# The down projection of a feed-forward block as seven products of quarters instead of eight, in two phases

## What was changed

The 512 tokens are cut into two halves, the 1024 output columns into two, and the 2816 hidden features into even and odd tiles. With A for the hidden values and B for the weights, all in quarters, the result is put together from seven products (Winograd's form of Strassen's scheme), each summed over 11 pairs of tiles. The first phase takes four of them: (A11-A21)(B22-B12), S1(B12-B11), S4 B22 and S2 T2, with S1 = A21+A22, S2 = S1-A11, S4 = A12-S2, T2 = B22-B12+B11. The second takes three: A11 B11, A12 B21 and A22(T2-B21). The sums of hidden quarters and of weight quarters are taken on GpSimd; hidden ones of a pair as soon as the pair is there, weight ones when the 1 MB of a pair has arrived. For the second phase half of the weights is loaded a second time. Each finished product is added by VectorE to (or subtracted from) one to four tiles of the residual. Both phases are written out, without loops.

```diff
+NP = FT // 2
+E_BANK = ((4, 5), (6, 7), (0, 1), (2, 3))
+OUT_ORDER = [(0, 1), (2, 1), (1, 1), (3, 1), (0, 0), (1, 0), (2, 0), (3, 0)]
...
+            for x in range(4):
+                for t in range(2):
+                    use(E_BANK[x][t], f"e{x}{t}")
+            for x in range(3):
+                for t in range(2):
+                    use(E_BANK[x][t], f"d{x}{t}")
...
+        def h_quarter(i, j, half):
+            at = i * 2 * T + j * T + half * 256
+            return hff_flat[:, at:at + 256]
...
+        def down_raw(g):
+            return (raw[:, 1, :], raw[:, 0, :], region(R2 + 2048, 2048))[g % 3]
+        def w_block(g, part):
+            b = 2 * ((g + 1) % 2) + part
+            return wring[:, b, :, :].rearrange("p a n -> p (a n)")
+        def h_block(g, part):
+            if g % 3 == 2:
+                return xs[:, part, 0:2, :].rearrange("p k t -> p (k t)")
+            return bs[:, part, g % 3 * 1024:g % 3 * 1024 + 1024]
+        def w_pieces(g):
+            r = down_raw(g)
+            if g < NP:
+                return [(0, 2, r[:, 512:1536]), (2, 1, r[:, 1536:2048]), (3, 1, t2_store(g))]
+            return [(0, 2, r[:, 0:1024]), (2, 1, r[:, 1024:1536])]
+        def pieces_before(g):
+            return 3 * min(g, NP) + 2 * max(g - NP, 0)
+        def h_pieces(g):
+            if g < NP:
+                return [(0, 1, h_quarter(g, 0, 1)), (1, 3, h_sums(g).rearrange("p a n -> p (a n)"))]
+            at = (g - NP) * 2 * T
+            return [(0, 1, h_quarter(g - NP, 0, 0)), (1, 2, hff_flat[:, at + T:at + 2 * T])]
+        def slot_used(eng, g, x):
+            if g in (NP - 2, NP - 1):
+                read(eng, f"e{x}1")
+            elif g < NP:
+                eng.wait_ge(down_used, 4 * g + x + 1)
+            else:
+                eng.wait_ge(down_used, 4 * (NP - 2) + 3 * (g - NP) + x + 1)
...
+            for g in range(2 * NP):
+                if g < 2:
+                    sync.wait_ge(hi_done, U_DOWN - 2 + 2 * g)
+                    sync.wait_ge(lo_done, U_DOWN - 2 + 2 * g)
+                if g >= 3:
+                    sync.wait_ge(dw_lo, pieces_before(g - 2))
+                k = 2 * (g % NP)
+                src = w_dn[:, k:k + 2, :] if g < NP else w_dn[:, k:k + 2, 0:512]
+                n = 2048 if g < NP else 1024
+                sync.dma_start(down_raw(g)[:, 0:n].rearrange("p (k n) -> p k n", k=2), src).then_inc(down_in[g % 3], 16)
...
+            def hidden_sums(i):
+                pool.wait_ge(hff_ready, 2 * i + 2)
+                a11, a21, a12, a22 = (h_quarter(i, j, half) for j in range(2) for half in range(2))
+                s1, s4, s2 = (h_sums(i)[:, n, :] for n in range(3))
+                link(add(s1, a21, a22))
+                sub(a21, a11, a21)
+                link(sub(s2, s1, a11))
+                sub(s4, a12, s2).then_inc(sum_ready, 1)
+            def down_sums(g):
+                r = down_raw(g)
+                b11, b12, b21, b22 = (r[:, n * 512:(n + 1) * 512] for n in range(4))
+                pool.wait_ge(down_in[g % 3], 16 * (g // 3 + 1))
+                link(sub(b21, b12, b11))
+                sub(b12, b22, b12).then_inc(t_ready, 1)
+                if g == 2:
+                    pool.wait_ge(hff_ready, FT)
+                if g >= 3:
+                    pool.wait_ge(h_lo, g - 2)
+                sub(t2_store(g), b22, b21).then_inc(t_ready, 1)
+            def down_last(g):
+                r = down_raw(g)
+                pool.wait_ge(down_in[g % 3], 16 * (g // 3 + 1))
+                sub(r[:, 1024:1536], t2_store(g - NP), r[:, 512:1024]).then_inc(t_ready, 1)
+            for i in range(NP - 1):
+                hidden_sums(i)
+            down_sums(0)
+            down_sums(1)
+            hidden_sums(NP - 1)
+            for g in range(2, NP):
+                down_sums(g)
+            pool.wait_ge(t_ready, 2 * NP)
+            for g in range(NP, 2 * NP):
+                down_last(g)
...
-            def up_round(i, first=False, split=None):
+            def up_round(i, first=False, last=False):
                 for j in range(4):
                     p = read(act, f"f{j}", i)
...
-                    split_next(act, split_hi, i, j)
+                    if not last:
+                        split_hi(act, U_UP + 4 + j, i)
+                    elif j in (0, 2):
+                        down_hi(j // 2)
                     if j < 2:
                         after_drain(act, f"f{j}", i)
                         A_(cv[:, j, :], cv[:, j, :], ACT.Silu).then_inc(gate_ready, 1)
...
+            def down_hi(g):
+                for n, (x, w, src) in enumerate(w_pieces(g)):
+                    if g >= NP and n == 0:
+                        act.wait_ge(down_in[g % 3], 16 * (g // 3 + 1))
+                    elif g >= NP:
+                        act.wait_ge(t_ready, NP + g + 1)
+                    elif n != 1:
+                        act.wait_ge(t_ready, 2 * g + 1 + n // 2)
+                    if g >= 2:
+                        slot_used(act, g - 2, x + w - 1)
+                    A_(w_block(g, 0)[:, x * 512:(x + w) * 512], src, ACT.Copy).then_inc(dw_hi, 1)
+            def hidden_hi(g):
+                if g < NP:
+                    act.wait_ge(sum_ready, g + 1)
+                if g == 2:
+                    read(act, f"f{2 * FT - 1}")
+                if g >= 3:
+                    slot_used(act, g - 3, 3 if g < NP else 2)
+                for x, w, src in h_pieces(g):
+                    ins = A_(h_block(g, 0)[:, x * 256:(x + w) * 256], src, ACT.Copy)
+                ins.then_inc(h_hi, 1)
             up_round(0, first=True)
             with act.Fori(1, FT // 2 - 1) as i:
                 up_round(i)
+            hidden_hi(0)
+            hidden_hi(1)
+            up_round(FT // 2 - 1, last=True)
+            for g in range(2, 2 * NP):
+                hidden_hi(g)
+                down_hi(g)
...
-            def up_round(i):
+            def up_round(i, last=False):
                 for j in range(4):
                     p = read(dve, f"f{j}", i)
                     dve.wait_ge(conv_ready, i * 4 + (j + 1))
...
-                    split_next(dve, split_lo, i, j)
+                    if not last:
+                        split_lo(dve, U_UP + 4 + j, i)
+                    elif j in (1, 3):
+                        down_lo(j // 2)
                     if j >= 2:
                         after_drain(dve, f"f{j}", i)
                         dve.wait_ge(gate_ready, i * 2 + (j - 1))
                         tt(hff_flat[:, bass.ds(i * (2 * T) + (j - 2) * T, T)], cv[:, j - 2, :], o, ALU.mult)\
                             .then_inc(hff_ready, 1)
...
+            def down_lo(g):
+                for n, (x, w, src) in enumerate(w_pieces(g)):
+                    at = slice(x * 512, (x + w) * 512)
+                    dve.wait_ge(dw_hi, pieces_before(g) + n + 1)
+                    tt(w_block(g, 1)[:, at], src, w_block(g, 0)[:, at].bitcast(f32), ALU.subtract).then_inc(dw_lo, 1)
+            def hidden_lo(g):
+                dve.wait_ge(h_hi, g + 1)
+                for x, w, src in h_pieces(g):
+                    at = slice(x * 256, (x + w) * 256)
+                    ins = tt(h_block(g, 1)[:, at], src, h_block(g, 0)[:, at].bitcast(f32), ALU.subtract)
+                ins.then_inc(h_lo, 1)
+            def to_output(name, i, j, t, op=ALU.add):
+                o = hres[:, 2 * i + t, j * 512:(j + 1) * 512]
+                return tt(o, o, read(dve, name)[:, :], op)
+            def product_out(x, t):
+                quarters = (((1, 0), (1, 1)), ((0, 1), (1, 1)), ((0, 1),), ((0, 1), (1, 0), (1, 1)))[x]
+                if x > 0:
+                    after_drain(dve, f"e{x - 1}{t}")
+                for i, j in quarters:
+                    ins = to_output(f"e{x}{t}", i, j, t)
+                drained(ins, f"e{x}{t}")
             with dve.Fori(0, FT // 2 - 1) as i:
                 up_round(i)
+            hidden_lo(0)
+            hidden_lo(1)
+            up_round(FT // 2 - 1, last=True)
+            for g in range(2, NP):
+                hidden_lo(g)
+                down_lo(g)
+            product_out(0, 0)
+            product_out(0, 1)
+            hidden_lo(NP)
+            product_out(1, 0)
+            product_out(1, 1)
+            product_out(2, 0)
+            down_lo(NP)
+            product_out(2, 1)
+            for g in range(NP + 1, 2 * NP):
+                hidden_lo(g)
+                down_lo(g)
+                if g < NP + 3:
+                    product_out(3, g - NP - 1)
+            for t in range(2):
+                after_drain(dve, f"e3{t}")
+                for i, j in ((0, 1), (1, 1), (0, 0), (1, 0)):
+                    ins = to_output(f"d0{t}", i, j, t)
+                    if j == 1:
+                        ins.then_inc(res_ready, 1)
+                ins.then_inc(left_ready, 1)
+            for t in range(2):
+                dve.wait_ge(left_ready, t + 1)
```

(64 more changed lines are left out.)

## What the kernel has to compute

```python
def conv_ffn(h, w_up, conv_w, conv_b, w_down):
    up = h @ w_up
    upc = lax.conv_general_dilated(
        up, conv_w.astype(up.dtype), window_strides=(1,), padding=[(CONV_W - 1, 0)],
        dimension_numbers=('NWC', 'WIO', 'NWC'), feature_group_count=2 * D_FF) + conv_b
    gate, val = upc[..., :D_FF], upc[..., D_FF:]
    return (jax.nn.silu(gate) * val) @ w_down
...
        h = h + conv_ffn(rms_norm(h, norm_ffn[l]), ffn_w_up[l], ffn_conv_w[l], ffn_conv_b[l], ffn_w_down[l])
```

## Where the time went without the edit

| | before |
|---|---|
| time, median of three runs | 691.51 us (690.8 to 693.09) |
| span of the profiled execution | 687.5 us |
| TensorE busy, whole span | 678.7 us (99%) |
| VectorE / ScalarE / GpSimd busy, whole span | 416.6 / 317.6 / 142.3 us |
| granted TensorE clock, all of the stretches from 430 us on | 1.00 |
| 590 to 600 us (down projection): VectorE / ScalarE / GpSimd busy | 3.62 / 3.16 / 0.00 us |
| last matmul starts at | 683.89 us |

### Profiler output for the unedited kernel

How to read it: one execution, slowest core, us unless ns; L and a number is a source line. 1 busy time by engine, 2 the same in 40 slices (tenths; PEclk the granted TensorE clock), 3 DMA queues, 4 the chain that set the end, 5 groups by cost and what they waited for, 6 DMA issues and landing times.

```text
span 687.5 us, 11261 instructions
## 1 busy us (share of the span) xinstructions
PE 678.7 (99%) x4105; PEld 562.4 (82%) x4105; DVE 416.6 (61%) x699; ACT 317.6 (46%) x558; POOL 142.3 (21%) x140
## 2 busy tenths in 40 slices
PE   8999999999999999999999999999999999999998
PEld 7978877877788788888988888888888888888886
DVE  4999997678765674649575545555545654333332
ACT  5738563867744564745443334333333532223310
POOL 4999995032221101510000000000000000000000
PEclk9999999999999999999999999999999999999999
DMA  8747554565210411111233132231323323233203
GB/s 259 227 139 125 164 143 130 167 195 208 68 57 1 153 51 73 62 62 41 83 123 122 61 122 85 98 121 62 122 63 120 101 82 123 67 116 109 74 0 123
DMA packets 63002, 73.99 MB, mean 108 GB/s; under 512 B 20873, under 2 KB 47796, under 8 KB 62836
## 3 DMA queue, kind: packets, MB, share of 16 engines
q1 hardware_dynamic: 59700, 67.17, 31.0%
q10 hardware_dynamic: 3264, 6.31, 2.8%
HBM read 68.08 MB, written 5.78 MB: 107 GB/s over the span
## 4 chain that ended last, share of the span: by engine, by line
PE 86%; POOL 4%; DMA 3%; ACT 3%; DVE 2%; SPq 1%; issue 1%; DVEq 0%; POOLq 0%; ACTq 0%
PE pb L517 25%; PE pb L519 25%; PE pb L518 25%; PE pb L1830 7%; PE pb L1833 4%; POOL F L706 2%; DMA raw<-in_w_in 1%; ACT F L913 1%; DMA F<-F 1%; DMA raw<-in_x_wkv 1%; DVE F L1300 1%; SPq L620 1%; ACT xs L913 0%; DVE wring L503 0%; POOL F L819 0%
## 5 line engine op out<-in xcount | busy, mean ns | idle before, releaser
L500 DVE TENSOR_TENSOR wring<-raw,wring 128x1024 fp32r<-128x1024 f32 x95 | 124.5, 1312 | 67.7 <-ACT wring L489 67.4
L517 PE MATMUL pb<-xs,wring 128*128 128x512 f32 (+1 forms) x448 | 165.3, 369 | 0.1
L519 PE MATMUL pb<-xs,wring 128*128 128x512 f32 (+1 forms) x448 | 164.2, 366 | 0.0
L518 PE MATMUL pb<-xs,wring 128*128 128x512 f32 (+1 forms) x448 | 164.1, 366 | 0.0
L489 ACT ACTIVATE wring<-raw 128x1024 fp32r<-128x1024 f32 x100 | 105.0, 1054 | 81.7 <-PE pb L519 70.9
L1306 DVE SCALAR_TENSOR_TENSOR F<-pb,ccol,F 128x511 f32<-128x511 f32 x88 | 66.0, 750 | 103.4 <-ACT F L913 97.5
L517 PEld LDWEIGHTS pb<-xs,wring 128*128 128x128 f32 x448 | 84.5, 189 | 14.4 <-issue 0.6
L517 PE MATMUL pb<-wring,bs 128*128 128x512 f32 x240 | 95.8, 399 | 0.1
L519 PEld LDWEIGHTS pb<-xs,wring 128*128 128x128 f32 x448 | 84.4, 189 | 14.0
L518 PEld LDWEIGHTS pb<-xs,wring 128*128 128x128 f32 x448 | 84.5, 189 | 13.3
L519 PE MATMUL pb<-wring,bs 128*128 128x512 f32 x240 | 93.6, 390 | 0.0
(11 more groups left out here) (148 smaller groups left out, 788.0 us busy)
## 6 DMA issues: line engine op xcount, KB each, us to landing
raw<-in_ffn_w_up SPq DMA_DIRECT2D x22, 1024.0 KB, 5.1
raw<-in_ffn_w_down SPq DMA_DIRECT2D x11, 1024.0 KB, 4.9
F<-in_x SPq DMA_DIRECT2D x8, 512.0 KB, 5.7
raw<-in_w_in ACTq DMA_DIRECT2D x4, 1024.0 KB, 5.9
raw<-in_w_out SPq DMA_DIRECT2D x4, 1024.0 KB, 4.8
raw<-in_w_in SPq DMA_DIRECT2D x3, 1024.0 KB, 7.2
raw<-in_x_wkv ACTq DMA_DIRECT2D x2, 1024.0 KB, 5.5
raw<-in_x_wkv SPq DMA_DIRECT2D x2, 1024.0 KB, 5.6
```

The source lines that it names most:

```text
L500: ins = nc.vector.tensor_tensor(w_unit(u, 1), raw_unit(u), w_unit(u, 0).bitcast(f32), ALU.subtract)
L517: nc.tensor.matmul(ps, lh, rh, start=first, stop=False)
L518: nc.tensor.matmul(ps, lh, rl_, start=False, stop=False)
L519: return nc.tensor.matmul(ps, ll, rh, start=False, stop=last)
```

## Forecast, written ahead of the run

The prediction took TensorE, a matmul every 0.227 us, to bound the down projection. Its sum was -15.0 (matmuls) + 2.9 (third pair) + 1.0 (between phases) + 1.3 (tail) = -9.8 us, so 681.7 us; predicted 682, range 678 to 688.

## Timing with the edit

The kernel now needs 1.3% more time.

| | before | after |
|---|---|---|
| time, median | 691.15 us (690.0 to 693.09) | 699.41 us (698.08 to 700.55) |
| ratio after/before, 95% interval | | 1.013 (1.0115 to 1.0146) |
| span of the profiled execution | 687.5 us | 697.7 us |
| first matmul of the down projection starts at | 564.28 us | 565.63 us |
| last matmul of the kernel starts at, by TensorE's timeline | 683.73 us | 694.03 us |

The change makes the kernel 8.3 us slower. The 66 matmuls are gone, and more than their time has come back as waiting. (The 683.89 us given with the profile before is where the chain of waits puts the last matmul; here both kernels are read from TensorE's timeline.) Here is the busy time by stretch of the kernel after.

The account below looks back on a forecast made before the run.

Parts of the forecast that it names:

- TensorE sets the time where the change acts: Down projection, from about 562 us: matmuls follow every 0.227 us; 462 replace 528, so 15.0 us leave the path.
- both just keep pace: Per pair of tiles: GpSimd needs 3.9 to 5.2 us, VectorE up to 5.2, against 5.4 us of TensorE.
- The third pair comes late: First phase: the third pair is ready at 13.8 us, TensorE has finished two pairs at 10.9, so it waits 2.9 us.
- Further waits in the first phase: First phase of the down projection: the sum has no term for waits beyond the third pair's 2.9 us.
- Between the phases TensorE is short by 1 us: VectorE adds 16 results beside its splits, 11 us more work; TensorE short about 1 us in the second phase's fourth pair.
- The tail costs 1.3 us: After the last matmul: queued additions end about 1.5 us behind it and four stores leave close together, 1.3 us more.
- The strongest way to the other side: GpSimd subtractions take 2.3 us instead of 1.72: 6.9 us a pair, 1.5 over TensorE in eight pairs, end near 694 us.

## Afterwards

### Why the prediction was wrong

The prediction said 682 us, range 678 to 688, faster with 0.90. The kernel took 699.4 us, 8.3 us more than before.

**The main cause** is that VectorE and GpSimd take turns, instruction by instruction, when GpSimd works and VectorE's instruction reads two SBUF tiles. All low parts (source minus high part) are of that kind, and GpSimd's sums read two SBUF tiles as well. In the first phase 22 of VectorE's 43 low parts from the third pair on were held back by 1.06 to 1.13 us each, 24.2 us in all, and the rest not at all.

Three runs show it. With nearly all of GpSimd's weight sums of the first phase left out, VectorE's untouched low parts of 1,024 and 512 columns went from 1,572 and 1,050 ns to 1,218 and 684 ns, and the kernel took 677.4 us instead of 699.4 (0.9825 of the kernel before instead of 1.013). With nearly all of VectorE's low parts left out instead, GpSimd's untouched sums went from 1,755 and 1,980 ns to 1,294 and 1,331 ns, and the kernel took 677.2 us. Each engine alone keeps up with TensorE's 5.44 us a pair of tiles, VectorE with 3.55 us and GpSimd with 3.92; the two together do not. And with the weight sums moved onto VectorE, the engine that had been 91% busy, the kernel took 685.7 us (0.9939 of the kernel before). VectorE's additions with a PSUM operand, which have one SBUF input, were not held: three of them beside a GpSimd subtraction took 1.87 us, and the subtraction 1.29.

The Trainium skill, page "SBUF — State Buffer", section "Who interferes with whom", states the rule: a VectorE instruction with two SBUF inputs contends with a GpSimd instruction that reads SBUF, and its section on the two sides of SBUF calls that an exclusive lock held for the whole instruction. The hold-ups of one size agree, and so do low parts cut down to 16 columns, 163 ns long alone and 568 ns in the mean beside GpSimd's subtractions. Two things the trace has otherwise. What a subtraction takes from VectorE is 1.10 us and not its recorded 1.29. And the second section gives the ports to whichever starts first, while here a subtraction that by its record started at 660.20 us let six VectorE instructions go ahead that started from 660.80 us on, and lasted 5.45 us.

Step by step:

- *TensorE sets the time where the change acts, and 66 matmuls of 0.227 us, 15.0 us, leave its path.* Right: 462 matmuls are 104.5 us, 15.0 less than the 119.5 of before.
- *VectorE needs at most 5.2 us a pair, GpSimd 3.9 to 5.2, so both just keep pace with TensorE's 5.4 us.* This is the step that failed. The prediction saw in the profile before that the engines slow each other, and took the slowest mean it found there, 1,697 and 1,720 ns, as the worst case for each engine by itself. (By the ratio of its own two rows, 1,697 to 1,225 ns, VectorE's 3.9 us would have been 5.4 and not 5.2.) Those were means over a stretch in which the other engine was in the way only at times: the 14 VectorE instructions behind the 1,697 ns lasted from 1.21 to 2.44 us. What had to be compared with 5.4 us was VectorE's own time for a pair plus the three GpSimd sums that it has to let in: 3.55 + 3 x 1.10 = 6.85 us, an estimate from the start times, and over the eight pairs behind the third 11 us more than TensorE's 5.44. In the changed kernel six pairs took 6.9 us each (VectorE's low parts of the third pair start at 578.74, of the ninth at 620.28 us): 21.3 us of VectorE's own, 16.6 us of hold-ups and a pause of 3.65 us, in which it waited for the weight sums of the ninth pair. GpSimd had waited 3.76 us for their load, and the first of them then lasted 5.63 us, as VectorE kept it out until it had nothing left to do. With the loads of those pairs left out the kernel still took 1.0109 of the time of the kernel before.
- *The third pair comes late, 2.9 us.* The wait was there and was 3.6 us. With most of the weight sums left out it was 1.5 us, and with most of the low parts left out 1.9 us.
- *Further waits in the first phase.* None were forecast. Six came, 13.8 us in all. The longest, 4.5 us, comes where TensorE takes pairs ten and eleven together and wants the eleventh as soon as three matmuls of the tenth are done, which the prediction did not see. With either engine's work taken out no such wait is left; with the sums on VectorE, which then runs at just TensorE's pace, it is 6.7 us.
- *Between the phases TensorE is short by 1 us.* It waited 0.7 us, at the last two pairs of the second phase and not at the fourth.
- *The tail costs 1.3 us.* It costs nothing: from the last matmul's start to the end it is 3.7 us, where it was 3.8. Eleven additions run back to back ahead of the last one, 0.60 us apart, but they are through in time: the last addition starts 0.42 us behind the last matmul's start, where it was 0.43, and the stores kept up.
- *Not in the sum: the clock.* Behind the three longest waits, 3.4 to 4.5 us, matmuls ran at the lower level, 0.43 us apart. All distances behind waits together lost 5.8 us, all but some 0.6 of it at the lower level. The page "TensorE: Matmul & The Clock Gate" of the Trainium skill, section "Wait — 56ns, not 53.3ns?", has 426.7 ns from start to start for 512 columns on the cold array, and the trace agrees with its 0.43. In both runs that took one side of the turns away, with the weight sums or the low parts left out, the clock stood at its upper level through the whole down projection.
- *The strongest way to the other side: GpSimd at 2.3 us a subtraction, near 694 us.* The direction and the place were right and the mechanism was half right. Its 6.9 us a pair is what was measured, but the prediction held it for one engine getting slower; it was two engines taking turns, and the fall of the clock came on top.

Of the 10.2 us between the two profiled spans, about -15.0 are the matmuls, +18.05 the waits, +5.8 the longer distances behind them and -0.15 the tail. The other 1.35 us had arisen before the down projection began, where the four experiments show 0.3 to 1.0 us with the same code; what they come from I did not settle.

What is left when either side is taken out, 677.4 and 677.2 us, is the matmuls' saving and the few waits that remain, 2.2 and 2.6 us from start to start: 689.5 - 15.0 + 2.2 is 676.7 us, and with 2.6 it is 677.1.

### What to carry to other kernels

Work put on GpSimd is free only while VectorE is not reading two SBUF tiles at once. Where it is, take the time that VectorE needs alone, from instructions that met nobody, add what each GpSimd instruction takes from it (here 1.10 us for a subtraction of 128x512), and hold the sum against the engine that sets the pace. A mean from a mixed stretch is neither the time alone nor the worst case. And where a loop ends by taking its last two steps together, the helpers have to be one step ahead, not just as fast.

### What the runs showed of the hardware that was not expected

- One GpSimd subtraction of 128x512 lasted 5.63 us and another 5.45 us in the changed kernel, and one 4.36 us in the run without the loads, against 1.29 us alone. In each case VectorE instructions that followed one another without a gap were let through first. Elsewhere in the same phase the two alternated one by one. What decides between the two stays open.
- VectorE's additions with a PSUM operand took 679 ns in the mean of the changed kernel and 688 in the kernel before, and those that met a GpSimd subtraction were as long as the others.
- VectorE's instructions of 0.69 us start 0.60 us apart when they are back to back, so three sums of 512 columns cost 1.9 us of its time with the sums on VectorE (577.82 to 579.74 us), and not the 2.1 that their lengths add up to.
